# The last attention queued behind the one with sinks, its first seven steps beside the last gate projection

### What does this kernel compute?

```python
qc = _rmsnorm(_split_heads(q_c, N_HEADS), c_qnorm_g[i])
gates = jax.nn.sigmoid(g_c.astype(jnp.float32)).reshape(bsz, slen, 3, N_HEADS)
o_c = _nsa_attention(qc, ...)          # gt[0] * o_cmp + gt[1] * o_slc + gt[2] * o_win
y_c = _merge_heads(o_c) * jax.nn.silu(z_c)
qd = _rmsnorm(_split_heads(q_d, N_HEADS), d_qnorm_g[i]).reshape(...)
o_d = _banded_attention(qd, kd, vd, slopes.reshape(SWA_KV_HEADS, r), SWA_WINDOW, d_sinks[i].reshape(...))
y_d = _merge_heads(o_d.reshape(...)) * jax.nn.silu(z_d)
y = jnp.concatenate([y_c, y_d], axis=-1)
x = x + jnp.einsum('bse,ed->bsd', y, w_out[layer])
```

### Which lines change?

On all three engines the attention "c" is queued behind "d" with one empty step between them. "ozc" takes five steps beside each of its four chunks instead of three: 20 steps, of which 12 are the rest of "d" and the compressed scores, one is empty and seven are the first of "c". The queue is no longer emptied between "ozc" and its gate. The other 13 steps of "c" run after the gate, as before without a projection. The first product of "c" with its gate, in its eighth step, now waits on the semaphore of the gate.

```diff
@@ dve_heads, mix @@
                     if y + i >= 4:
                         e.wait_ge(s["y_lo"], y + i - 3)
+                    if kind == "c":
+                        e.wait_ge(s["z_silu"], 5)
                     e.wait_ge(s["hd_mix"], x["u"] + 1)
@@ pe_second @@
-            pe_side.queue.append(both(pe_heads(e, "d"), pe_compressed_scores(e)))
+            pe_side.queue += [both(pe_heads(e, "d"), pe_compressed_scores(e)), idle(1), pe_heads(e, "c")]
             pe_fm(e, "ozd", w, 8, cols(2584, 4), hb_hi, hb_lo, TC, beside=2)
-            pe_fm(e, "ozc", w, 8, cols(1304, 4), hb_hi, hb_lo, TC, beside=3)
-            pe_side.flush()
-            pe_side.queue.append(pe_heads(e, "c"))
+            pe_fm(e, "ozc", w, 8, cols(1304, 4), hb_hi, hb_lo, TC, beside=5)
             pe_side.flush()
@@ act_second @@
-            act_side.queue.append(both(act_heads(e, "d"), act_compressed_scores(e)))
+            act_side.queue += [both(act_heads(e, "d"), act_compressed_scores(e)), idle(1), act_heads(e, "c")]
             act_fm(e, "ozd", C4, lambda m, ps: copies(e, "ozd", lambda m: ZD[:, m, :])(m, ps[:, 0:TC]), beside=2)
             act_sigmoid(e, 3, ZD, ZS, ("ozd", 3))
-            act_fm(e, "ozc", C4, lambda m, ps: copies(e, "ozc", lambda m: ZC[:, m, :])(m, ps[:, 0:TC]), beside=3)
-            act_side.flush()
+            act_fm(e, "ozc", C4, lambda m, ps: copies(e, "ozc", lambda m: ZC[:, m, :])(m, ps[:, 0:TC]), beside=5)
             act_sigmoid(e, 4, ZC, ZS, ("ozc", 3))
-            act_side.queue.append(act_heads(e, "c"))
             act_side.flush()
@@ dve_second @@
-            dve_side.queue.append(both(dve_heads(e, "d"), dve_compressed_scores(e)))
+            dve_side.queue += [both(dve_heads(e, "d"), dve_compressed_scores(e)), idle(1), dve_heads(e, "c")]
             dve_fm(e, "ozd", C4, None, beside=2)
             dve_silu(e, 3, ZD, ZS)
-            dve_fm(e, "ozc", C4, None, beside=3)
-            dve_side.flush()
+            dve_fm(e, "ozc", C4, None, beside=5)
             dve_silu(e, 4, ZC, ZS)
-            dve_side.queue.append(dve_heads(e, "c"))
             dve_side.flush()
```

### What does the profiler show before the change?

One profiled execution on the slowest core, in us unless ns is written; L12 is line 12 of the kernel. 1 busy time (PEld: TensorE's weight loads), 2 busy tenths in 40 slices (PEclk: granted clock), 3 DMA queues, 4 the chain that ended last, 5 costly groups with the idle time before them and its releaser, 6 DMA issues.

```text
span 2252.2 us, 29205 instructions
## 1 busy us (share of the span) xinstructions
PE 2029.5 (90%) x11943; PEld 1697.8 (75%) x11943; DVE 1093.9 (49%) x1746; ACT 916.7 (41%) x1503; POOL 91.9 (4%) x157
## 2 busy tenths in 40 slices
PE   5999999999998878979999997798999786798889
PEld 5788899978885556758888875646899785587747
DVE  4435322335336774264444225344765479555652
ACT  4334323343334443153333114533654442754653
POOL 4200000000001100010000001000000000000000
PEclk8999999999999989979999997878899898789967
DMA  8433333435555242313332330402566642154301
GB/s 241 144 121 95 115 120 121 122 100 154 168 159 168 94 126 62 94 56 94 101 96 87 97 94 24 110 13 75 148 181 176 192 132 86 46 122 111 89 10 38
DMA packets 397220, 246.65 MB, mean 110 GB/s; under 512 B 28199, under 2 KB 393237, under 8 KB 397088
## 3 DMA queue, kind: packets, MB, share of 16 engines
q1 hardware_dynamic: 390672, 228.46, 34.9%
q0 software_dynamic: 6096, 16.14, 2.1%
q10 hardware_dynamic: 320, 0.20, 0.0%
HBM read 239.50 MB, written 5.24 MB: 109 GB/s over the span
## 4 chain that ended last, share of the span: by engine, by line
PE 80%; DVE 10%; ACT 5%; DMA 3%; issue 2%; POOL 0%; SPq 0%; ACTq 0%; DVEq 0%; POOLq 0%
PE bank L392 18%; PE bank L393 17%; PE bank L394 17%; PE bank L447 4%; PE bank L449 3%; PE bank L448 3%; DVE t L359 2%; DVE t L1766 2%; DMA t<-in_ada_w 2%; PE bank L1072 2%; PE bank L1912 1%; PE bank L564 1%; PE bank L884 1%; PE bank L956 1%; DVE t L1821 1%
## 5 line engine op out<-in xcount | busy, mean ns | idle before, releaser
L392 PE MATMUL bank<-t,t 128*128 128x512 f32 (+1 forms) x2308 | 815.3, 353 | 38.5 <-DVE t L615 23.4
L393 PE MATMUL bank<-t,t 128*128 128x512 f32 (+1 forms) x2308 | 794.5, 344 | 0.0
L394 PE MATMUL bank<-t,t 128*128 128x512 f32 (+1 forms) x2308 | 794.0, 344 | 0.0
L359 DVE TENSOR_TENSOR t<-t,t 128x1024 fp32r<-128x1024 f32 (+3 forms) x454 | 524.6, 1173 | 538.3 <-ACT t L350 537.9
L350 ACT ACTIVATE t<-t 128x1024 fp32r<-128x1024 f32 (+3 forms) x454 | 458.4, 1017 | 583.1 <-PE bank L394 389.5
L392 PEld LDWEIGHTS bank<-t,t 128*128 128x128 f32 x2308 | 447.4, 194 | 111.4 <-issue 48.4
L393 PEld LDWEIGHTS bank<-t,t 128*128 128x128 f32 x2308 | 449.2, 195 | 49.9 <-issue 2.9
L394 PEld LDWEIGHTS bank<-t,t 128*128 128x128 f32 x2308 | 448.1, 194 | 49.2
L447 PE MATMUL bank<-t,t 128*128 128x256 f32 (+1 forms) x672 | 193.6, 288 | 7.6 <-DVE t L702 3.6
L448 PE MATMUL bank<-t,t 128*128 128x256 f32 (+1 forms) x672 | 191.4, 285 | 0.0
L449 PE MATMUL bank<-t,t 128*128 128x256 f32 (+1 forms) x672 | 191.4, 285 | 0.0
(11 more groups left out here) (302 smaller groups left out, 1807.7 us busy)
## 6 DMA issues: line engine op xcount, KB each, us to landing
t<-in_ada_w SPq DMA_DIRECT2D x96, 512.0 KB, 5.0
t<-in_ffn_w_in SPq DMA_DIRECT2D x88, 512.0 KB, 3.8
t<-in_m_w_v SPq DMA_DIRECT2D x32, 512.0 KB, 3.4
t<-in_m_w_qk SPq DMA_DIRECT2D x32, 512.0 KB, 4.0
t<-in_ffn_w_out SPq DMA_DIRECT2D x32, 512.0 KB, 3.7
t<-in_e_w_in SPq DMA_DIRECT2D x28, 512.0 KB, 3.8
t<-in_o_w_in SPq DMA_DIRECT2D x18, 512.0 KB, 3.9
t<-in_m_w_og SPq DMA_DIRECT2D x16, 512.0 KB, 4.3
```

The costliest lines, as they stand in the source:

```text
L359: e.tensor_tensor(wlo[n % SPLIT][:, 0:m], raw[n % RAW][:, 0:m], whi[n % SPLIT][:, 0:m].bitcast(F32), ALU.subtract).then_inc(s["w_split"], 1)
L392: e.matmul(o, wh[:, k, :], hi(kk), start=kk == 0, stop=False, skip_group_check=True)
L393: e.matmul(o, wh[:, k, :], lo(kk), start=False, stop=False, skip_group_check=True)
L394: t = e.matmul(o, wl[:, k, :], hi(kk), start=False, stop=kk == K - 1, skip_group_check=True)
```

### What were the times without the change?

| | |
|---|---|
| median of 3 runs | 2254.89 us (2251.61 to 2254.91) |
| profiled execution, its own time | 2253.94 us |
| span of its profile | 2252.2 us |
| mean granted TensorE clock | 0.922 |
| TensorE busy | 2029.5 us, 90% |
| VectorE busy | 1093.9 us, 49% |
| ScalarE busy | 916.7 us, 41% |
| TensorE's share of the chain that ended last | 80% |

### What happened to the run time?

Run time stayed within half a per cent, down by 0.31%.

The change takes 2244.15 us (median of 20 runs, 2238.54 to 2254.82) against 2251.70 us (median of 20) for the kernel before: ratio 0.9969, 95% interval 0.9955 to 0.9982, so 7.0 us less, between 4.1 and 10.1. The profiled span is 2243.5 us against 2252.2, and 3.75 us of these 8.7 lie ahead of everything that the change touches: the first matmul of the compressed scores, up to which both programs do the same, starts at 2104.11 before and at 2100.36 after. I therefore measure from this matmul to the first of the output projection, "the stretch" from here on: 117.63 us before, 111.55 after, 6.08 less. From there to the end the change takes 31.59 us against 30.46, so 4.95 us of the span are its own.

The account below looks back on a forecast made before the run. Bound by TensorE: dense at 2.4 GHz beside the gate projections, then at 1.2 GHz in the lone last attention. 4.4 + 2 - 1 - 1.5 - 2 is 2 us, plus 2.5 for full clock: 4.5 us less, 2250.5 us, between 2243 and 2260.

Parts of the forecast that it names:

- What bounds: Last attention after the gate projections: runs alone, TensorE at 1.2 GHz sets the end; the thirteen steps that stay cost 50.85 us.
- nothing dense stands beside them: Thirteen steps between the eighth step's start and the output projection: reason given for expecting the low clock again, 50.85 us.
- The earlier start of the first scores: After the sink attention: scores follow its last product directly, 4.4 us won; the older attention sheds 1.6 chunks, some 2 us.
- The seven steps: Beside the projection: 3.04 us each, 21 us, plus 1.5 us weight splits, against 20 us; full clock adds about 2.5 us gain.
- The gate behind them: Sigmoid and product behind the seven steps: about 4 us, half under TensorE's eighth step, so 2 us lost.
- The other side: Under the seven steps: thinly spread dense matmuls let TensorE fall to 1.2 GHz, some 8 us more, 2258 us; slower 0.25.

### Why was the prediction right, and where its steps missed?

The forecast was 2250.5 us, 4.5 less than before, as the likeliest case, and 2244.15 us was measured: 0.31% less (0.18 to 0.45%). The direction and the order of the size stand; the way to them was partly wrong, and that the sum came near is in part luck.

The main cause, shown by runs. From the first matmul of the compressed scores to the first of the output projection (the stretch) the kernel before takes 117.63 us and the change 111.55. Two things make this. First the order: with the seven steps put ahead of the gate but nothing beside them, it is 114.06 us, 3.57 less, of which 3.17 are that the last attention's first scores no longer wait for the gate's table load (1.28 us), sigmoid (1.06) and product (1.23). Second the clock: with five idle matmuls behind each of these bare steps it is 111.74 us, 2.32 less and within 0.2 us of the change. Matmuls keep TensorE at 2.4 GHz through the seven steps; that they are the projection's own does not matter for the time. The 2.32 us are read from one profile of each kernel; the timed runs of these two do not tell them apart (0.9977 and 0.9982 of the kernel before).

**What bounds.** That TensorE at 1.2 GHz bounds the last attention, and that its thirteen remaining steps would do so again, was right for all but the first of them: the eighth step and the beginning of the ninth still run at 1.00, and from 2167 to the output projection the granted clock is 0.50, as in the kernel before.

**Why the clock is low there.** For the thirteen steps behind the gate the prediction gave "nothing dense stands beside them" as the reason. That step failed. In the change TensorE stands still for 2.39 and 1.75 us while the gate is made. With 32 idle matmuls put behind the eighth and ninth steps, 24 of them in the first of these standstills, the same bare steps hold 2.4 GHz nearly to their end and the stretch takes 101.06 us. With the gate left out of the change it takes 97.16 us. In the kernel before, too, TensorE stood still, for 6.73 us, ahead of the attention's first transposes, and its clock was 0.50 from then on; with idle matmuls there and behind the first seven steps, it held 2.4 GHz nearly to the end and the stretch took 100.99 us. So the gate costs the change 14.4 us, of which only 4.5 are the delay itself and 9.9 the clock that it brings down. The Trainium skill ("TensorE: Matmul & The Clock Gate", section "Why this matters for your kernels") tells one to leave no long idle gap between bursts of matmuls, lest the clock drop mid-kernel; the trace agrees, with three transposes in 0.55 us before the standstills of the change and in 0.87 behind them.

**The earlier start of the first scores.** Forecast were 4.4 us for the gate out of the way and 2 us from the sink attention, 6.4 together; measured are 3.34. The sink attention ends 0.97 us earlier, not 2, and behind its last product 2.05 us still pass, in which TensorE does projection matmuls and an empty step before it makes the first scores.

**The seven steps.** This is the term that was mis-sized. I counted seven loops of 3.04 us and 1.5 us for weight splits, 2.5 us more than today, and gave 2.5 back for the full clock: nothing in sum. Measured is 4.59 us less: from the first scores to the eighth step five loops of 3.05 us pass, 15.32 us in all against 19.91, and the split falls into a wait.

**The gate behind them.** Forecast was a loss of 2 us, and from the eighth step to the output projection the change takes 52.77 us against 50.92, so 1.85 more. That the two agree is luck. The delay alone is 4.51 us, as the change with the gate left out shows up to the tenth step; 2.66 of it come back because the eighth step and part of the ninth still run at the full clock. And the larger price, the clock that the gate's standstill brings down behind them, was not seen: the forecast took the low clock of the thirteen steps (50.85 us) as given.

**The other side.** The feared way to a slower kernel, the clock falling already under the seven steps, did not come: the granted clock is 1.00 up to 2165.

The term that was too large (the start, by 3.1 us) and the one that was too small (the seven steps, by 4.6 us) cancelled in part: 4.5 us forecast, 6.08 in the stretch. In the profiled runs 3.75 us of the spans' difference (8.7) arose ahead of the change, and the output projection gave 1.13 us back, as its first matmuls ran at the low clock for 4.8 us instead of 2.2; the reason for the latter was not tried.

### What carries over to other kernels?

Where TensorE feeds a chain of small steps, look for the standstill ahead of the stretch with the low clock, not only at the load within it: here 32 idle matmuls at the standstill for the gate shorten the stretch by 10.5 us, more than the 6.1 of the whole change. Price work that is moved under other work by the loop that paces it, and count the loops between the two marks that matter; the weight split of 1.22 us that fell into a wait here delayed no step. And take a mark up to which both programs are the same: without it 3.75 us that arose ahead of the change would have been put down to it; in the eight profiles of this case the mark lies between 2096.69 and 2107.15 us.

### What did the runs show of the hardware?

In these traces the clock depends on what was before, and not only on how busy TensorE is. TensorE busy 49.84 of 51.00 us with the attention's matmuls stayed at 0.50 in the kernel before, and the same matmuls, with TensorE busy 8.06 of 10.00 us, stayed at 1.00 where the gate's standstill was filled or left out. The Trainium skill ("TensorE: Matmul & The Clock Gate", section "What's actually happening") says that activity releases the throttle; for this attention the trace differs, since 50 us of nearly unbroken activity did not. The output projection's matmuls behind it did, as the chain of waits of the kernel before shows (start, us, what):

```profile
2223.53 0.21 PE bank L448
...
2223.94 0.12 PE bank L447
```

They go from 0.21 us each to 0.12, 2.2 us after the first of them; in the change it took 4.8. What in the two kinds of matmul makes this difference was not tried.
